# Attention: place of the next tile's row maximum in VectorE's order of work

**Trace summary.** One profiled execution on the slowest core, in us unless ns is written; L12 is line 12 of the kernel. 1 busy time (PEld: TensorE's weight loads), 2 busy tenths in 40 slices (PEclk: granted clock), 3 DMA queues, 4 the chain that ended last, 5 costly groups with the idle time before them and its releaser, 6 DMA issues. The chain is left out here.

```text
span 4542.5 us, 65858 instructions
## 1 busy us (share of the span) xinstructions
PE 3785.6 (83%) x27974; PEld 2693.5 (59%) x27974; DVE 1513.0 (33%) x2735; ACT 818.6 (18%) x1295; POOL 381.9 (8%) x487
## 2 busy tenths in 40 slices
PE   4996356999999378888877798999995889899995
PEld 1883124888888135555556445777773554476774
DVE  2433445666665234444443310111014421011112
ACT  2113341111111242223310311000003021100001
POOL 0000000111100040000000013000002001200001
PEclk7997667999998688888878898999996989999997
DMA  5224763110100473000013104766642110667654
GB/s 208 81 78 149 252 222 124 52 58 33 56 35 7 144 285 133 2 2 2 0 49 105 58 14 168 251 208 224 224 172 102 41 62 19 230 232 243 230 196 184
DMA packets 278369, 560.42 MB, mean 123 GB/s; under 512 B 18496, under 2 KB 119376, under 8 KB 275296
## 3 DMA queue, kind: packets, MB, share of 16 engines
q1 hardware_dynamic: 230080, 381.02, 24.9%
q0 software_dynamic: 48032, 175.66, 10.2%
HBM read 409.40 MB, written 147.23 MB: 123 GB/s over the span
## 5 line engine op out<-in xcount | busy, mean ns | idle before, releaser
L2118 PEld LDWEIGHTS experts_ps<-experts_xt,experts_wg 128*128 128x128 f32 x2176 | 329.8, 195 | 29.9 <-issue 27.5
L2118 PE MATMUL experts_ps<-experts_xt,experts_wg 128*128 128x192 f32 (+2 forms) x2176 | 342.8, 317 | 4.1 <-ACT experts_xt L2191 2.1
L2118 PE MATMUL experts_ps<-experts_xt,experts_wu 128*128 128x192 f32 (+2 forms) x2176 | 330.9, 310 | 0.0
L2118 PEld LDWEIGHTS experts_ps<-experts_xt,experts_wu 128*128 128x128 f32 x2176 | 322.7, 190 | 0.0
L2147 PE MATMUL experts_ps<-experts_wd,experts_hid 128*128 128x512 f32 x512 | 251.3, 648 | 1.5 <-issue 1.5
L1368 PEld LDWEIGHTS at_ps<-at_v_tok,at_prob_t 128*128 128x128 f32 x1344 | 188.9, 222 | 96.9 <-DVE at_rot_sin L1502 56.1
L1368 PE MATMUL at_ps<-at_v_tok,at_prob_t 128*128 (+1 forms) x1344 | 195.7, 308 | 56.1 <-DVE at_rot_sin L1502 42.6
L2238 DVE TENSOR_TENSOR experts_hid<-experts_act_g,experts_ps 128x384 f32<-128x384 f32 (+1 forms) x64 | 33.3, 521 | 549.1 <-PE experts_ps L2118 314.9
L1497 DVE COPY at_prob_t<-at_ps 128x512 f32<-128x512 f32 (+1 forms) x208 | 116.9, 586 | 268.1 <-PE at_ps L1363 266.5
L1395 PE MATMUL at_ps<-at_nrm 96*128 96x512 f32 (+1 forms) x416 | 201.4, 626 | 3.4 <-DVE at_nrm L1505 3.4
L870 PE MATMUL ms_ps<-ms_small_t,ms_t 64*64 64x64 f32 x3200 | 189.9, 220 | 0.0
(11 more groups left out here) (356 smaller groups left out, 6324.7 us busy)
## 6 DMA issues: line engine op xcount, KB each, us to landing
experts_wg<-in_moe_gate SPq DMA_DIRECT2D x34, 2048.0 KB, 8.7
experts_wu<-in_moe_up SPq DMA_DIRECT2D x34, 2048.0 KB, 13.7
experts_wd<-in_moe_down SPq DMA_DIRECT2D x34, 2048.0 KB, 10.3
mi_mod_w<-in_mod_w POOLq DMA_DIRECT2D x16, 2048.0 KB, 10.0
steps<-mi_kinds SPq DMA_DIRECT2D x80, 320.0 KB, 4.6
ms_data<-steps SPq DMA_DIRECT2D x20, 1280.0 KB, 9.0
xb<-at_zero POOLq DMA_DIRECT2D x44, 512.0 KB, 21.6
yb<-at_zero POOLq DMA_DIRECT2D x44, 512.0 KB, 57.3
```

The costliest lines, as they stand in the source:

```text
L2118: mm = nc.tensor.matmul(to[:, f, 0:cols], w[:, k, at], xt[:, k, 0:cols], start=k == 0, stop=k == KD - 1)
```

**Starting point.**

| | before |
|---|---|
| median of 3 executions | 4553.24 us (4545.65 to 4554.65) |
| the profiled execution | 4544.07 us |
| its span | 4542.5 us |
| mean granted TensorE clock | 0.888 |
| busy: TensorE matmul (PE) | 3785.6 us (83%) |
| busy: VectorE (DVE) | 1513.0 us (33%) |
| busy: ScalarE (ACT) | 818.6 us (18%) |
| attention stretch, 1660 to 2365 us: PE, DVE, ACT busy | 595.49, 311.27, 205.00 us of 705 us |
| granted clock in that stretch | 0.85 |

**Reference program.**

```python
def attention(q, k, v):
    s = jnp.einsum('bqhd,bkhd->bhqk', q, k).astype(jnp.float32) * ATTN_SCALE
    pr = jax.nn.softmax(s, axis=-1).astype(v.dtype)
    return jnp.einsum('bhqk,bkhd->bqhd', pr, v)
...
    q, k = rms_norm(q, q_gain), rms_norm(k, k_gain)
    if rope is not None:
        q, k = apply_axial_rope(q, *rope), apply_axial_rope(k, *rope)
...
    yb_lat = blocked_attention(q_l, jnp.concatenate([k_c, k_l], axis=1), jnp.concatenate([v_c, v_l], axis=1))
    yb_ctx = attention(q_c, k_c, v_c)
```

**Modification.** Only the condition under which VectorE calls `tops` (and with it `norm` in steps 5 and 6) is changed: behind the eviction whose first block is 0, in place of the one whose end is the tile's last block. In steps with ten blocks it stands behind the first of three evictions instead of the third. In steps 8 and 9, which have one eviction, both conditions name the same place. No instruction is added or taken out.

```diff
--- before.py
+++ after.py
@@ -1519,7 +1519,7 @@
                     nc.vector.reciprocal(inv_total[:, t:t + 1], total[:, t:t + 1]).then_inc(inv_ready, 1)
                     for item in step_items(k, not last):
                         read(banks, item, own, 1 - par, h + 1)
-                        if item[:1] + item[3:] == ("turn", keys[t]):
+                        if item[0] == "turn" and item[2] == 0:
                             if k + 1 < NT:
                                 tops(k + 1, own, h)
                             elif not last:
```

**Estimate beforehand.** The prediction took TensorE's order of work to bound attention. It added 40 us for 7 heads, 11 us for the last head and 8 us for the clock, 59 us in sum, giving 4612 us, 8 times in 10 between 4585 and 4645 us.

**After the run.** The kernel now needs 2.7% more time.

| | after |
|---|---|
| median of 4 executions | 4675.22 us (4670.55 to 4677.03) |
| kernel before, timed beside it | 4553.94 us |
| ratio to the kernel before | 1.0269, 95% interval 1.0251 to 1.0286 |
| profiled execution's span | 4675.5 us |
| mean granted TensorE clock | 0.869 |

What follows compares the result with a forecast made beforehand.

Steps and rivals of the forecast that it cites:

- the direction and its mechanism: Attention: earlier maximum and exponential return next to nothing, while later evictions delay TensorE; chance 0.91 for slower.
- an early exponential: Attention's turns: they wait for the exponential only 1.6 us in all, so having it earlier returns next to nothing.
- the third group of turned blocks: TensorE's third turn in a step: it needs the second eviction's bank, so it moves by 1.6 us.
- the shift itself: Delays in attention's steps: 5.7 us a head, 40 us for 7 heads, plus 11 us in the last head.
- the moved turn: Third turn of the typical middle step: start near 2164.6, sum near 2164.95, 1.65 us lost.
- the first tile: First tile of a head: projections and sums hide the delay, estimated cost 0.
- the clock's term: Longer gaps in attention cost TensorE some clock: 8 us added.
- The rival named in the prediction: 4.45 us gap shortens, clock holds, some 4 us in each of 7 heads; about 4540 us; faster by over 0.2%: 0.04.

**Why the kernel became slower, and by twice what was forecast.**

The change moves VectorE's row maximum of the next tile from behind the last of three evictions of turned probabilities to behind the first, in the eight steps of each of 8 heads that have three evictions (k = 0 to 7 of the ten tiles of queries). In steps 0 to 6 this maximum is 1,280 wide and takes 1.48 us, in step 7 it is that of a context tile, 256 wide, and takes 0.41 us. The program went from 4553.94 to 4675.22 us (ratio 1.0269, 1.0251 to 1.0286).

**The main cause.** TensorE waits for the second and third eviction before it can go on. In steps 0 to 6, 1.48 us of maximum and 0.15 us of negation now stand ahead of them. This opens gaps in TensorE's work, and with them its granted clock over the attention heads falls from 0.85 to 0.76: 2,648 matmul records that took 586.08 us take 686.40 us. Of the 133.1 us that the heads became longer in the profiled executions, 100.3 us are these slower matmuls and 32.8 us idle time (counted by cause, worked out below: 82 to 89 us the clock, 44 to 51 us the delays themselves). What shows it is the changed kernel with 203 extra matmuls of 96 x 256, whose results nobody reads, put into the gaps: it took 4575.51 us, about 93 us less (ratios 1.0064 against 1.0269, a difference of 0.0205 of 4544 us), with the clock at 0.89. More work made it faster, as it kept the clock up.

**Right: the direction and its mechanism.** The prediction said that an early exponential returns next to nothing, as the turns waited for it only 1.6 us in all. They now wait 1.2 us. It said that the third group of turned blocks would be held up by 1.6 us. In step 4 it now starts 2.97 us behind the first eviction, where it started 1.34 us behind it: 1.63 us. The turns' wait for evictions rose from 2.4 to 71.2 us, part of which replaces waits that stood a little later.

**Nearly right: the shift itself.** It was put at 5.7 us for each of seven heads and 11 us for the last, 51 us in all. TensorE's idle time in the changed kernel rose by only 32.8 us, as where the clock is low some waits vanish inside the longer matmuls. With the gaps filled the shift can be read at a high clock. From the first turn to the products, steps 1 to 5 of a middle head became 0.74, 0.58, 0.55, 1.19 and 2.38 us longer than in the kernel before (forecast: 1.05, 0.7, 1.0, 1.65 and 2.5 us), and step 6 became 0.76 us shorter (forecast: 0.7 us). That is 4.7 us a head, without step 7, where the low clock disturbs both kernels; in the last head it is 1.56 us in each of seven steps. Together this gives an estimate of 44 us. The windows over the heads give another: the filled kernel takes 24.2 us longer than the kernel before (717.70 against 693.50 us), although its matmuls without the 96.4 us of filling take 26.8 us less (559.3 against 586.08 us), and the sum of the two is 51 us. The 0.64% (0.44 to 0.85), about 29 us, by which the filled kernel is slower than the kernel before is thus not the shift alone but the shift less what the higher clock gave back.

The forecast has a slip in step 4: it set the moved turn near 2164.6 us, but 2162.61 + 1.6 is 2164.2 us. So it had 1.65 us where the measured way from the first eviction to the next sum grew by 1.27 us, from 1.98 to 3.25 us: that sum used to wait 0.20 us for ScalarE, and behind the late turn it follows at once. In the first tile the delay was hidden behind ScalarE, as said. In step 5, where the normalisation stood in the way too, the gap in the changed kernel was 2.60 us, and from the first turn to the products it was 2.54 us more (from 3.76 us, 2168.57 to 2172.33, to 6.30 us, 2243.41 to 2249.71).

**Wrong: the clock's term.** The prediction added 8 us for it, from a single place: after 4.45 us idle twenty products had taken 4.53 us. It took the low clock as something that follows a gap of that size, and gave no working for 8 us. In fact the added gaps were of 1.1 to 2.6 us, and the clock fell with them: behind the 1.55 us of step 4 the products took 4.37 us, and in the last head, where a gap of 0.35 us and one of 2.17 us come in every step, a step went from 6.89 us to as much as 13.12 us. The last head alone was put at 11 us and cost 32.9 us (74.95 to 107.85 us). The term was 100 us and not 8 us, counted as the longer matmuls in the trace; counted as what is left of the 133.1 us beside a shift of 44 to 51 us, it was 82 to 89 us. These three windows over the same steps of the last head (kernel before, changed kernel, gaps filled; length, TensorE's busy time and count, then the other engines, the clock third from the end) show both parts apart:

```profile
2309.53:2353.11 43.58, 37.85 (x236) 28.83 (x237) 21.56 (x38) 10.52 (x19) 0.00 (x0) 1.00 0.00 1
```
```profile
2401.92:2479.66 77.74, 64.22 (x237) 46.97 (x237) 20.18 (x37) 10.77 (x20) 0.00 (x0) 0.65 0.00 1
```
```profile
2324.77:2377.72 52.95, 48.23 (x285) 37.30 (x285) 20.18 (x37) 10.76 (x20) 0.00 (x0) 1.00 0.00 1
```

The shift costs 9.4 us (52.95 - 43.58), the clock 24.8 us (77.74 - 52.95). Before, TensorE held 2.4 GHz throughout these steps, although it too had two gaps in each step, of 0.35 and 0.61 us; the clock of 0.65 is a mixture of 2.4 and 1.2 GHz, as the single steps show (products of 2.45, 3.22, 3.34, 4.27 and 4.50 us for the same work). The Trainium skill, "TensorE: Matmul & The Clock Gate", section "A second HAM failure mode: psum-queue depth-cycling", describes for another kernel, of bf16 matmuls, short idle times between groups of matmuls, while PSUM banks are cycled through, that make the clock swing between its two levels. This trace agrees: products of 2.42 us before and of up to 4.50 us after, with no gap over 2.17 us in these steps.

**The rival named in the prediction did not come.** The thought was that the gap of 4.45 us in step 6 would get short enough for the clock to hold there. It was split, into 2.50, 0.16 and 1.36 us, and from the turns to the products the step did get shorter (8.88 to 8.12 us), by about the 0.7 us forecast. But the products behind it took 4.53 us as before:

```profile
2262.57 0.44 PE L1363 MATMUL at_ps<-ident,at_prob 128*128 128x128 f32 x2 [2.50 <-DVE at_prob_t L1497]
2263.17 1.10 PE L1386 MATMUL at_ps<-at_nrm,at_rot 96*96 96x512 f32 x2 [0.16 <-DVE at_rot_sin L1502]
2265.62 4.53 PE L1368 MATMUL at_ps<-at_v_tok,at_prob_t 128*128 x20 [1.36 <-DVE at_rot_sin L1502]
```

**Not the early exponential.** The clock might have fallen because ScalarE and VectorE now work beside other matmuls. In the kernel before, with the needed maximum and the exponential left late, a second, useless maximum and negation behind the first eviction gave a ratio of 1.0251 (1.0215 to 1.0287); the changed kernel, with only the normalisation put back to its old place, gave 1.0255 (1.0227 to 1.0283). The delay alone makes the same loss within the intervals, which would hide a difference of up to some 20 us. The useless maximum without the negation, 0.19 us less delay in the last head, gave 1.0191 (1.0170 to 1.0212).

**With only the last eviction late, two thirds of the loss stay.** With the maximum behind the second eviction the ratio was 1.0182 (1.0165 to 1.0199) against 1.0269: the third turn is on time, but the last head's products still wait 2.17 us for the last eviction, and the two rotation steps wait behind VectorE.

What stays open: the share of the moved normalisation (1.0255 without it, 1.0269 with it, intervals that overlap), and which pattern of gaps it takes. In six of the seven heads with preparation the clock held through the gaps of 1.08 to 1.15 us in steps 1 to 3 and fell in step 4, behind 1.55 us. In the first head it fell a step earlier, behind the 1.12 us of step 3, after just such gaps in steps 1 and 2, through which the granted clock was 1.00. One difference there is that the DMA engines are busy (share 1.02 against 0.01 in a middle head); no run tells whether it matters. Step 3 of the first head in the changed kernel:

```profile
1689.91 0.44 PE L1363 MATMUL at_ps<-ident,at_prob 128*128 128x128 f32 x2 [1.12 <-DVE at_prob_t L1497]
1690.19 1.32 PE L1383 MATMUL at_ps<-at_sq,ones 96*96 96x512 f32 x2
1691.30 4.37 PE L1368 MATMUL at_ps<-at_v_tok,at_prob_t 128*128 x20
```

So the length of a single gap does not decide it, and no run varied the gaps one at a time.

**What to carry to other kernels.**

Where TensorE is near its limit and runs at full clock, price a new gap of a microsecond or two in a repeated step not only by its length but also by the matmuls behind it at half speed: here the delays cost 44 to 51 us, and with the slower matmuls the heads took 133 us more. Before moving work ahead on an engine that feeds TensorE, ask what waits for the result (here almost nothing: 1.6 us) and what waits for the instructions pushed back (here nearly every step). A cheap test for such a loss is to fill the gap with matmuls that nobody reads: if the kernel gets faster with more work, it was the clock.

**What the runs showed of the hardware beyond what was expected.**

- Gaps of 1.12, 1.15 and 1.12 us in three steps that follow one another were enough once, in the first head of the changed kernel: twenty products behind the third took 4.37 us in place of 2.34 us. In the six other heads with preparation three gaps of 1.08 to 1.15 us were not enough.
- Gaps of 0.35 and up to 2.17 us in each step of the last head were enough to bring the granted clock from 1.00 to 0.65, with no longer gap between; gaps of 0.35 and 0.61 us left it at 1.00.
- A difference of 0.19 us in the delay (a gap of 1.98 against 2.17 us in the last head) went with a ratio of 1.0191 against 1.0251. The intervals, 1.0170 to 1.0212 and 1.0215 to 1.0287, do not overlap: 56 times 0.19 us are 11 us, and the times are 22 us apart by the medians, 27 us by the ratios. The two kernels were timed on different chips, each against the kernel before on its own.
- With useless matmuls in the gaps the clock over the heads was 0.89, above the 0.85 of the kernel before: some of the slow stretch behind step 6 went away too. The twenty products of that step took 2.77 to 4.53 us in the seven heads with preparation, where in the kernel before they took 4.50 or 4.53 us in each, behind 4.41 to 4.45 us of idle time.
